# A hybrid mixer layer on eight cores: five instructions change places in stage two, and TensorE instead of VectorE computes a second quarter of the gate row

## The chip, the cores and the metric

One Trainium2 chip, all 8 cores, each with 256 of the 2048 tokens. The metric is device time in microseconds (us) of the slowest core. A core has TensorE (PE: matrix products into PSUM), VectorE (DVE), ScalarE (ACT), GpSimd (POOL), and SyncE (SP), which issues nearly all the loads. Each engine runs its own list of instructions in order; semaphores tie the lists together. No core sends anything to another.

## The reference, cut to what matters

```
mod = silu(c) @ w_ada + b_ada                  # 1024 -> 3 * 1024
shift, scale, gate = split(mod, 3)
h = layer_norm(x) * (1 + scale) + shift
xa, ga, u, v, gb = split(h @ w_in)             # 512 columns each
ya = pool_mixer(xa, w_pool, pool_scale) * silu(ga)      # window averages 2, 4, 8, 16, less xa, times w_pool
yb = gelu(u) * (w_sgu @ layer_norm(gelu(v)) + b_sgu) * silu(gb)     # in chunks of 128 tokens, 4 heads
y = concat(ya, yb) @ w_out
z = 2 ** 0.25 * x + gate * y
out = layer_norm(z) * ln_g + ln_b
```

All is float32. Every core computes the whole of `mod` for itself, from its own copy of `w_ada`.

## The kernel before, in words

**Products.** A float32 weight or activation is split into a high part (rounded to the fast fp32r type, by ACT) and a low part (the float less the high part, by DVE). A product is then three fast matmuls: high*high, high*low, low*high (`product`, lines 822 to 826).

**Stage one** takes the eight row blocks of `w_in` for v, u, gb and ga (k = 0 to 7). For each, DVE sums two rows of `w_ada` against silu(c) (`column_sum`, line 604; silu(c) lies spread in `c_row`), which gives shift and scale, splits the weights (`low_a`, line 575), and PE accumulates.

**Stage two** has twelve units of 512 KB of weights, `w_b`. Units 0 to 3 are the xa products; units 4 to 11 the rows of `w_out`, of which 4 to 7 are multiplied through all five output pieces at once, and 8 to 11 piece by piece, so that the pieces end one after the other. For each unit ACT makes the high part (`high_b`, line 428) and DVE the low part (`low_b`, line 580). Units 8 and 9 need the split of the pooled half of y, pair 0 (`y_low_of(0)`, line 706), units 10 and 11 that of pair 1 (`y_low_of(1)`). Between these splits DVE does the statistics of v (`v_stats_of`, lines 638 to 640), the offset of its normalisation (`v_offset_of`, line 645), the SGU's gates and products with PSUM (`sgu_bias`, `y_sgu`, line 673), the two narrow pooling windows (`pool_narrow_groups`, lines 687 to 693), the output of the pooling branch (`y_pool`, line 700) and the gate columns. GpSimd raises v's variance to the power -0.5 (line 376), masks w_sgu with a select (line 380), and sums the two wide pooling windows (lines 366 to 372).

**The gate row** has 1024 columns. Six of its eight blocks of 128 are summed by DVE (`gate_of`, pairs 0 to 2, two blocks of 128x1024 each), and turned to rows by PE (`gate_as_rows`, a transpose of a broadcast column). The last 256 columns are multiplied by PE in four strips of 32 columns of the array (`gate_strips`): silu(c) is broadcast to 32 columns as the weights, the `w_ada` tile is the moving side, and the four partial sums lie in four strips of PSUM bank 5. ACT copies them (line 549), DVE adds the bias to one row (line 806), and a product with ones adds the strips up.

**Orders.** All orders are written out by hand: SP's from line 315, ACT's from line 454, DVE's from line 743, PE's from line 851 on. The load queue is first in, first out. `load_m` (line 296) loads a 1 MB tile of `w_ada` into one of three slots; `GATES_AFTER` says behind which unit's load each of the four gate tiles is asked for. `load_b` (line 313) waits for the splits that free its slot.

**The end.** For each of five output pieces DVE multiplies by the gate row (line 716), adds x (line 717) and takes statistics (line 720); then the last normalisation and the stores.

Of the kernel before, what the change touches and what calls it, by code (L numbers as in the profile page):

```python
# [19 lines left out]
ALU = mybir.AluOpType  # L20
# [5 lines left out]
P = 128  # L26
# [4 lines left out]
G = 4  # L31
PAIRS = G // 2
# [22 lines left out]
PIECEWISE = OUT_LAST  # L55
LN_POOL = 2 * P
M_SLOTS = 3
STRIPS, STRIP = 4, 32
GATES_AFTER = (1, 5, 7, 10)
SMALLS = 2 * G * P + G * HALO + G  # L60

GATE_PAIRS, GATE_PAIRS_DVE = KT // 2, KT // 2 - 1
QUARTER = D // 4
V_C, V_MOD, V_GATE, V_SCALE = 0, KT, 3 * KT, 3 * KT + 2 * GATE_PAIRS_DVE
V_LN_G, V_LN_B, V_ROWS = V_SCALE + G, V_SCALE + 2 * G, V_SCALE + 3 * G

# [17 lines left out]
def hybrid_layer(nc, x, x_halo, mods, mods_first, w_a, w_a_halves, w_b, vectors, rows, smalls, out):  # L85
# [3 lines left out]
    with ExitStack() as ctx:  # L89
# [35 lines left out]
        gate_sums, gatec = sb("gate_sums", [P, 2 * GATE_PAIRS_DVE]), sb("gate_cols", [P, 2 * GATE_PAIRS_DVE])  # L125
        gate_bias = sb("b_gate_row", [1, QUARTER])
# [12 lines left out]

        y = xT[:, :, :].rearrange("p k t -> p (k t)")[:, 0:KT * TOKENS].rearrange("p (k t) -> p k t", k=KT)
        z, gateB = xn, pooled[:, :, :].rearrange("p g t -> p (g t)")
        gate_parts = ug[:, 0, 0:QUARTER]
        LN_SLOT = KT % M_SLOTS + 1 - M_SLOTS
        lngB, lnbB = mF[:, LN_SLOT, 0, :], mF[:, LN_SLOT, 1, :]
        assert LN_SLOT == (KT + 1) % M_SLOTS and LN_SLOT != (KT + 3) % M_SLOTS
# [139 lines left out]
        @block.sync  # L286
        def _(sp):
            def load_m(i):
                if i >= M_SLOTS:
                    before = i - M_SLOTS  # L290
                    if before < KT:
                        sp.wait_ge(mod_summed, 2 * (before + 1))
                    else:
                        assert before - KT < GATE_PAIRS_DVE
                        sp.wait_ge(gate_summed, 2 * (before - KT + 1))
                sp.dma_start(mF[:, i % M_SLOTS, :, :], mods[i]).then_inc(m_landed[i % M_SLOTS], 16)

            def load_a(k):
                if k >= A_LAND:
                    wait_split_a(sp, k - A_LAND)  # L300
                if k in A_HALVES:
                    for half in range(2):
                        cut, rows_in = slice(half * D, (half + 1) * D), w_a_halves[2 * A_HALVES.index(k) + half]
                        sp.dma_start(a_land(k)[:, cut], rows_in).then_inc(a_landed[k % A_LAND][half], 16)
                else:
                    sp.dma_start(a_land(k), w_a[k]).then_inc(a_landed[k % A_LAND][0], 16)

            def load_b(n):
                if n >= B_SLOTS:
# [12 lines left out]
            load_b(0)  # L322
            load_b(1)
            sp.dma_start(small[:, :], smalls).then_inc(small_landed, 16)
            assert GATES_AFTER[0] == 1
            load_m(KT)
            for n in range(2, B_UNITS):
                load_b(n)
                for pair, unit in enumerate(GATES_AFTER):
                    if unit == n:  # L330
                        load_m(KT + pair)
            sp.wait_ge(gate_summed, 4)
            for i, row in enumerate((lngB, lnbB)):
                cut = slice(HALF + i * D, HALF + (i + 1) * D)
                sp.dma_start(row, rows[:, cut].broadcast_to([P, D])).then_inc(ln_landed, 16)
            for ready, nth, j, first, last in ((z_ready, 1, 0, 0, HALF), (z_ready, 2, 0, HALF, D), (z_last, 1, 1, 0, HALF),
                                               (z_last, 2, 1, HALF, D - LN_POOL), (z_last_pool, 1, 1, D - LN_POOL, D)):
                sp.wait_ge(ready, nth)
                sp.dma_start(out_tiles[j][:, first:last], z[:, j, first:last]).then_inc(out_stored, 16)
            sp.wait_ge(out_stored, 5 * 16)  # L340
# [71 lines left out]
        def _(act):  # L412
# [97 lines left out]
            act.wait_ge(gb_done, 1)  # L510
            for pair in range(PAIRS):
                nc.scalar.activation(sgb[:, pair, :], bank[:, GB_BANK + pair, :], ACT.Silu).then_inc(gb_silu, 1)
            v_norm_of(0)
            high_b(2)
            v_norm_of(1)
            act.wait_ge(a_done, KT)
            for pair in range(PAIRS):
# [3 lines left out]
            def copy_xa(nth):  # L521
# [23 lines left out]
            high_b(11)  # L545
            act.wait_ge(gate_rows, 1)
            nc.scalar.activation(gateB[:, half_cols(0)], bank[:, GATE_BANKS[0], :], ACT.Copy).then_inc(gate_ready, 1)
            act.wait_ge(gate_strips_done, 1)
            nc.scalar.activation(gate_parts, bank[:, STRIPS_BANK, 0:QUARTER], ACT.Copy).then_inc(gate_parts_ready, 1)
            act.wait_ge(gate_rows, 2)  # L550
            nc.scalar.activation(gateB[:, HALF:HALF + QUARTER], bank[:, GATE_BANKS[1], 0:QUARTER], ACT.Copy)
            nc.scalar.activation(gateB[:, HALF + QUARTER:], bank[:, GATE_BANKS[1], QUARTER:], ACT.Copy, scale=1.0 / STRIP)\
                .then_inc(gate_ready, 1)

            def z_times_rstd(j, cut, bias):
# [13 lines left out]
        def _(dve):  # L569
# [48 lines left out]
            def gate_cols_of(first, last):  # L618
                dve.wait_ge(gate_summed, last)
                vec.tensor_tensor(gatec[:, first:last], gate_sums[:, first:last], cols[:, V_GATE + first:V_GATE + last],  # L620
                                  ALU.add).then_inc(gatec_ready, 1)

            def h_float_of(k):
                wait_copied(dve, k)
# [129 lines left out]
            for k in range(KT):  # L754
# [12 lines left out]
                for part in range(1, A_PARTS[k]):  # L767
                    low_a(k, part)
            v_stats_of(0)
            v_stats_of(1)  # L770
            low_b(0)
            v_offset_of(0)
            low_b(1)
            v_offset_of(1)
# [9 lines left out]
            low_b(4)  # L784
            y_low_of(3)
            low_b(5)
            pool_narrow_groups()
            low_b(6)
            low_b(7)
            gate_of(1, 0)  # L790
            low_b(8)
            gate_of(1, 1)
            gate_cols_of(0, G)
            low_b(9)
            for pair in range(PAIRS):
                y_pool(pair)
            y_low_of(0)
            low_b(10)
            y_low_of(1)
            low_b(11)  # L800
            for part in range(2):
                gate_of(2, part)
            gate_cols_of(G, 2 * GATE_PAIRS_DVE)
            dve.wait_ge(gate_parts_ready, 1)
            dve.wait_ge(b_gate_landed, 16)
            vec.scalar_tensor_tensor(out=gate_parts[0:1, :], in0=gate_bias[:, :], scalar=float(STRIP), in1=gate_parts[0:1, :],
# [12 lines left out]
        def _(pe):  # L819
# [147 lines left out]

            def gate_strips():  # L970

                pe.wait_ge(gb_silu, PAIRS)
                wait_landed_m(pe, KT + GATE_PAIRS_DVE)
                tile = mF[:, (KT + GATE_PAIRS_DVE) % M_SLOTS, :, :].rearrange("p s d -> p (s d)")
                for k in range(KT):
                    i = k % STRIPS
                    last = mm(bank[i * STRIP:(i + 1) * STRIP, STRIPS_BANK, 0:QUARTER],
                              csilu[:, k:k + 1].broadcast_to([P, STRIP]), tile[:, k * QUARTER:(k + 1) * QUARTER],
                              start=(k < STRIPS), stop=(k >= STRIPS), skip_group_check=True)
                last.then_inc(gate_strips_done, 1)  # L980

            def gate_as_rows(half):

                pe.wait_ge(gatec_ready, half + 1)
                if half == 0:
                    pe.wait_ge(ya_ready, G)
                for i in range(half * G, min(half * G + G, 2 * GATE_PAIRS_DVE)):
                    last = as_rows(bank[:, GATE_BANKS[half], i % G * P:(i % G + 1) * P], gatec[:, i:i + 1])
                if half == 1:
                    pe.wait_ge(gate_bias_added, 1)  # L990
                    last = mm(bank[:, GATE_BANKS[1], QUARTER:], ones[:, :], gate_parts, start=True, stop=True)
                last.then_inc(gate_rows, 1)

            pe.wait_ge(bias_ready, 1)
            for n in range(OUT_FIRST, OUT_LAST):
# [6 lines left out]
                last.then_inc(b_done, 1)  # L1002
                if n == OUT_LAST - 2:
                    pool_product()
            for piece in range(len(OUT_PIECES)):
                for n in range(PIECEWISE, B_UNITS):
                    if piece == 0:
                        pe.wait_ge(y_low, 3 + (n - PIECEWISE) // 2)
                        if n == B_UNITS - 1:
                            gate_as_rows(0)  # L1010
                            gate_strips()
                        wait_split_b(pe, n)
                    last = out_product(n, piece, start=False, stop=(n == B_UNITS - 1))
                    if piece == 1 and n == PIECEWISE + 1:
# [57 lines left out]
```

## Time and profile before

| | |
|---|---|
| runs shown | 120.77, 122.99, 125.7 us; median 122.99 |
| profiled execution | 121.54 us; spans of the cores 117.7 to 119.8 us |
| slowest core | core 6, span 119.8 us |
| busy in that span | DVE 102.5 us (86%), PE 98.2 (82%), ACT 60.8 (51%), POOL 24.2 (20%) |
| chain that ended last | DVE 50%, DMA 22%, PE 12%, ACT 7%, issue 3% |
| loads | 30.01 MB read from HBM, mean 260 GB/s over the span |

Times are counted from the span's start on core 6. A row of a timeline merges neighbours of one kind and gives start, length, engine, line, operation, out<-in, shapes and number; in brackets the engine's idle time before it and what ended that. The chain of waits goes back from the last instruction, at each step to what released it. Most plain float32 matmuls show as two records.

### The profile page before, as it was taken

To read this page: it belongs to the slowest core of one execution; us is meant where nothing else is said; L and a number is where in the kernel's file an instruction comes from. 1 tells how busy PE (TensorE), PEld (TensorE's weight loads), DVE (VectorE), ACT (ScalarE), POOL (GpSimd) and SP (SyncE) were. 2 spreads that over 40 slices of the span, in tenths; PEclk is the share of its full clock that TensorE was granted. 3 is DMA by queue.
4 is the path that set the end of the run, shared out by engine and by line. 5 is a ranking of instruction groups with operands and counts; after the bars stand their busy time and mean duration, and the time that the engine had idled before them with its cause. 6 is when DMAs were issued, how large, how long until landed. Compare 5 with 4: busy or idle time off the path is not lost.

```text
span 119.8 us, 1790 instructions; the slowest of 8 cores (117.7 to 119.8 us)
## 1 busy us (share of the span) xinstructions
PE 98.2 (82%) x637; PEld 85.5 (71%) x637; DVE 102.5 (86%) x201; ACT 60.8 (51%) x107; POOL 24.2 (20%) x32
## 2 busy tenths in 40 slices
PE   0193948959999999999999799999989989999100
PEld 0161927949797989897979789999868856889000
DVE  0196097979999999899999989999999999979991
ACT  0537749282626080808379999957660063204010
POOL 2023100000000000000001820599800000006970
PEclk9999999999999999999999999999999999999985
DMA  2899999999999999999999999998993460000224
GB/s 46 192 356 304 319 346 323 298 353 347 345 356 334 347 339 342 350 335 327 355 316 327 353 346 317 309 315 308 338 306 149 115 238 5 0 0 0 88 88 175
DMA packets 6580, 31.17 MB, mean 260 GB/s; under 512 B 752, under 2 KB 1051, under 8 KB 4396
## 3 DMA queue, kind: packets, MB, share of 16 engines
q1 hardware_dynamic: 6224, 29.99, 75.0%
q10 hardware_dynamic: 348, 1.07, 3.3%
q8 instruction: 5, 0.08, 0.3%
q14 instruction: 3, 0.02, 0.1%
HBM read 30.01 MB, written 1.05 MB: 259 GB/s over the span
## 4 chain that ended last, share of the span: by engine, by line
DVE 50%; DMA 22%; PE 12%; ACT 7%; issue 3%; ACTq 1%; DVEq 1%
DMA w_float<-in_w_a 12%; DVE w_ada L604 12%; DMA w_ada<-in_mods_first 11%; DVE w_low L575 9%; DVE w_low L580 8%; ACT w_high L418 4%; PE banks L824 3%; DVE y_low L706 3%; PE banks L826 3%; PE banks L825 3%; DVE x_norm L717 2%; DVE x_norm L729 2%; DVE gate_b L716 2%; ACT h_high L437 2%; DVE gate_b L673 1%
## 5 line engine op out<-in xcount | busy, mean ns | idle before, releaser
L824 PE MATMUL banks<-h_high,w_high 128*128 128x256 f32 (+1 forms) x128 | 36.8, 288 | 0.7 <-DVE w_low L580 0.7
L826 PE MATMUL banks<-h_high,w_low 128*128 128x256 f32 (+1 forms) x128 | 36.1, 282 | 0.0
L825 PE MATMUL banks<-h_low,w_high 128*128 128x256 f32 (+1 forms) x128 | 36.1, 282 | 0.0
L604 DVE SCALAR_TENSOR_TENSOR w_ada<-w_ada,c_row 128x1024 f32<-128x1024 f32 x22 | 26.1, 1219 | 3.5 <-DMA w_ada<-in_mods_first 3.5
L418 ACT ACTIVATE w_high<-w_float 128x512 fp32r<-128x512 f32 (+1 forms) x26 | 17.9, 721 | 16.6 <-DMA w_float<-in_w_a 13.9
L824 PEld LDWEIGHTS banks<-h_high,w_high 128*128 128x128 f32 x128 | 24.2, 189 | 2.3 <-issue 1.1
L825 PEld LDWEIGHTS banks<-h_low,w_high 128*128 128x128 f32 x128 | 24.1, 189 | 0.3 <-issue 0.2
L826 PEld LDWEIGHTS banks<-h_high,w_low 128*128 128x128 f32 x128 | 24.1, 189 | 0.0
L575 DVE TENSOR_TENSOR w_low<-w_float,w_high 128x512 fp32r<-128x512 f32 (+1 forms) x26 | 20.9, 812 | 1.4 <-ACT w_high L418 1.1
L824 PE MATMUL banks<-w_high,y_high 128*128 128x512 f32 (+1 forms) x40 | 14.8, 370 | 1.1 <-DVE y_low L706 0.5
L580 DVE TENSOR_TENSOR w_low<-w_float,w_high 128x1024 fp32r<-128x1024 f32 x12 | 15.1, 1264 | 0.3 <-ACT w_high L428 0.3
L825 PE MATMUL banks<-w_low,y_high 128*128 128x512 f32 (+1 forms) x40 | 14.0, 349 | 0.0
L826 PE MATMUL banks<-w_high,y_low 128*128 128x512 f32 (+1 forms) x40 | 14.0, 349 | 0.0
L376 POOL TENSOR_TENSOR v_rstd<-v_var_eps,minus_half 128x4 f32<-128x4 f32 x2 | 2.9, 1470 | 53.2 <-DVE v_var_eps L640 53.2
L428 ACT ACTIVATE w_high<-w_float 128x1024 fp32r<-128x1024 f32 x12 | 12.6, 1059 | 1.6 <-DMA w_float<-in_w_b 1.6
L824 PEld LDWEIGHTS banks<-w_high,y_high 128*128 128x128 f32 x40 | 7.5, 188 | 3.3 <-DVE y_low L706 1.2
L831 PE MATMUL banks<-w_high,h_high 128*128 128x512 f32 x16 | 5.7, 434 | 4.0 <-ACT h_high L437 2.7
L437 ACT ACTIVATE h_high<-x_norm_turned,mod_cols 128x272 fp32r<-128x272 f32 x8 | 4.9, 612 | 7.3 <-DVE mod_cols L611 7.3
L826 PEld LDWEIGHTS banks<-w_high,y_low 128*128 128x128 f32 x40 | 7.5, 189 | 1.1
L825 PEld LDWEIGHTS banks<-w_low,y_high 128*128 128x128 f32 x40 | 7.5, 188 | 1.0
L445 ACT ACTIVATE y_high<-x_norm_turned 128x512 fp32r<-128x512 f32 x4 | 2.5, 631 | 7.7 <-DVE x_norm_turned L700 6.3
L831 PEld LDWEIGHTS banks<-w_high,h_high 128*128 128x128 f32 x16 | 2.4, 188 | 5.6 <-issue 4.0
(110 smaller groups left out, 140.5 us busy)
## 6 DMA issues: line engine op xcount, KB each, us to landing
w_ada<-in_mods SPq DMA_DIRECT2D x11, 1024.0 KB, 14.3
w_float<-in_w_a SPq DMA_DIRECT2D x6, 1024.0 KB, 13.8
w_float<-in_w_b SPq DMA_DIRECT2D x12, 512.0 KB, 10.2
w_float<-in_w_a_halves SPq DMA_DIRECT2D x4, 512.0 KB, 13.3
w_ada<-in_rows SPq DMA_DIRECT2D x2, 512.0 KB, 4.6
out<-x_norm SPq DMA_DIRECT2D x3, 256.0 KB, 2.0
sgu_pool_count_keep<-in_smalls SPq DMA_DIRECT2D x1, 546.0 KB, 11.7
x<-in_x SPq DMA_DIRECT2D x1, 512.0 KB, 5.7
```

The costliest lines, as they stand in the source:

```text
L376: gp.tensor_tensor(vrs[:, j, :], vve[:, j, :], minus_half[:, :], ALU.pow).then_inc(v_rstd, 1)
L418: nc.scalar.activation(a_split(k)[0][:, cut], a_land(k)[:, cut], ACT.Copy).then_inc(w_high, 1)
L428: nc.scalar.activation(b_split(n)[0], b_land(n), ACT.Copy).then_inc(w_high, 1)
L437: nc.scalar.activation(hH[:, k, :], xT[:, k, :], ACT.Identity, bias=modc[:, k, 0:1], scale=modc[:, k, 1:2])\
L575: vec.tensor_tensor(low, a_land(k)[:, part_cols(k, part)], high.bitcast(F32), ALU.subtract).then_inc(w_low, 1)
L580: vec.tensor_tensor(low, b_land(n), high.bitcast(F32), ALU.subtract).then_inc(w_low, 1)
L604: vec.scalar_tensor_tensor(out=block_of, in0=block_of, scalar=1.0, in1=c_row[:, :], op0=ALU.mult, op1=ALU.mult, accum_out=total).then_inc( ...
L706: vec.tensor_tensor(pair_of(yL, pair), pair_of(y, pair), pair_of(yH, pair).bitcast(F32), ALU.subtract)\
L824: mm(to, sh, mh, start=start, stop=False, **check)
L825: mm(to, sh, ml, start=False, stop=False, **check)
L826: return mm(to, sl, mh, start=False, stop=stop, **check)
L831: last = mm(bank[:, V_BANK + j, :], h[:, k, tile_cols(j)], w[:, 0:HALF], start=start, stop=stop)
```

## The change

- In SP's order, the gate tile 0 of `w_ada` (number 8) is asked for behind unit 2 of `w_b`, not behind unit 1.
- In ACT's order, `high_b(2)` comes ahead of `v_norm_of(0)`.
- In DVE's order, `low_b(0)` comes ahead of `v_stats_of(1)`, `low_b(6)` ahead of `pool_narrow_groups`, and `low_b(9)` behind `y_pool` and `y_low_of(0)`.
- DVE sums four blocks of the gate row instead of six: the sums of pair 2 go, behind `low_b(11)`, with their bias addition.
- PE multiplies the last 512 columns instead of 256, from two tiles of `w_ada`: rows 0 to 511 behind the pool product, rows 512 to 1023 at the old place. The copy and the bias row become 512 wide; the second half of the gate row is now one product with ones of 512 columns instead of two transposes and one of 256.
- The gate row lies in `c_row` instead of `pooled_less_x`.

```
-GATES_AFTER = (1, 5, 7, 10)
+GATES_AFTER = (2, 5, 7, 10)
-GATE_PAIRS, GATE_PAIRS_DVE = KT // 2, KT // 2 - 1
+GATE_PAIRS, GATE_PAIRS_DVE = KT // 2, KT // 4
...
-        z, gateB = xn, pooled[:, :, :].rearrange("p g t -> p (g t)")
-        gate_parts = ug[:, 0, 0:QUARTER]
+        z, gateB = xn, c_row
+        gate_parts = ug[:, 0, :]
...
+            high_b(2)
             v_norm_of(0)
-            high_b(2)
             v_norm_of(1)
...
-            act.wait_ge(gate_strips_done, 1)
-            nc.scalar.activation(gate_parts, bank[:, STRIPS_BANK, 0:QUARTER], ACT.Copy).then_inc(gate_parts_ready, 1)
+            act.wait_ge(gate_strips_done, 2)
+            nc.scalar.activation(gate_parts, bank[:, STRIPS_BANK, :], ACT.Copy).then_inc(gate_parts_ready, 1)
             act.wait_ge(gate_rows, 2)
-            nc.scalar.activation(gateB[:, HALF:HALF + QUARTER], bank[:, GATE_BANKS[1], 0:QUARTER], ACT.Copy)
-            nc.scalar.activation(gateB[:, HALF + QUARTER:], bank[:, GATE_BANKS[1], QUARTER:], ACT.Copy, scale=1.0 / STRIP)\
+            nc.scalar.activation(gateB[:, half_cols(1)], bank[:, GATE_BANKS[1], :], ACT.Copy, scale=1.0 / STRIP)\
                 .then_inc(gate_ready, 1)
...
             v_stats_of(0)
+            low_b(0)
             v_stats_of(1)
-            low_b(0)
             v_offset_of(0)
             low_b(1)
             v_offset_of(1)
...
             low_b(5)
+            low_b(6)
             pool_narrow_groups()
-            low_b(6)
             low_b(7)
             gate_of(1, 0)
             low_b(8)
             gate_of(1, 1)
-            gate_cols_of(0, G)
-            low_b(9)
+            dve.wait_ge(gate_summed, KT // 2)
+            vec.tensor_tensor(gatec[:, :], gate_sums[:, :], cols[:, V_GATE:V_GATE + KT // 2], ALU.add).then_inc(gatec_ready, 1)
             for pair in range(PAIRS):
                 y_pool(pair)
             y_low_of(0)
+            low_b(9)
             low_b(10)
             y_low_of(1)
             low_b(11)
-            for part in range(2):
-                gate_of(2, part)
-            gate_cols_of(G, 2 * GATE_PAIRS_DVE)
...
-            def gate_strips():
-                pe.wait_ge(gb_silu, PAIRS)
-                wait_landed_m(pe, KT + GATE_PAIRS_DVE)
-                tile = mF[:, (KT + GATE_PAIRS_DVE) % M_SLOTS, :, :].rearrange("p s d -> p (s d)")
-                for k in range(KT):
-                    i = k % STRIPS
-                    last = mm(bank[i * STRIP:(i + 1) * STRIP, STRIPS_BANK, 0:QUARTER],
-                              csilu[:, k:k + 1].broadcast_to([P, STRIP]), tile[:, k * QUARTER:(k + 1) * QUARTER],
-                              start=(k < STRIPS), stop=(k >= STRIPS), skip_group_check=True)
+            def gate_strips(nth):
+                pair = GATE_PAIRS_DVE + nth
+                if nth == 0:
+                    pe.wait_ge(gb_silu, PAIRS)
+                wait_landed_m(pe, KT + pair)
+                tile = mF[:, (KT + pair) % M_SLOTS, :, :].rearrange("p s d -> p (s d)")
+                for i in range(STRIPS):
+                    k = nth * STRIPS + i
+                    last = mm(bank[i * STRIP:(i + 1) * STRIP, STRIPS_BANK, :], csilu[:, k:k + 1].broadcast_to([P, STRIP]),
+                              tile[:, half_cols(i)], start=(nth == 0), stop=(nth == 1), skip_group_check=True)
                 last.then_inc(gate_strips_done, 1)
...
-                if half == 1:
+                else:
                     pe.wait_ge(gate_bias_added, 1)
-                    last = mm(bank[:, GATE_BANKS[1], QUARTER:], ones[:, :], gate_parts, start=True, stop=True)
+                    last = mm(bank[:, GATE_BANKS[1], :], ones[:, :], gate_parts, start=True, stop=True)
...
                 if n == OUT_LAST - 2:
                     pool_product()
+                    gate_strips(0)
...
                         if n == B_UNITS - 1:
                             gate_as_rows(0)
-                            gate_strips()
+                            gate_strips(1)
```

## Rows read from the trace of the kernel before

**Rows 1.** Busy by stage: length, then PE, PEld, DVE, ACT, POOL, clock, DMA share, GB/s.

```profile
15.00:63.80 48.80, 44.80 (x315) 40.09 (x314) 46.10 (x83) 25.58 (x45) 0.00 (x0) 1.00 1.00 338
63.80:98.80 35.00, 33.31 (x218) 29.85 (x216) 34.30 (x70) 24.08 (x44) 13.74 (x11) 1.00 0.86 284
98.80:105.60 6.80, 6.78 (x43) 5.07 (x44) 5.87 (x10) 1.64 (x4) 0.00 (x0) 1.00 0.01 2
```

**Rows 2.** Chain of waits, in order of time: start, us, what held it.

```profile
71.19 0.86 PE banks L948 x2
...
98.16 0.61 DVE y_low L706
...
98.82 0.50 PE banks L824
...
100.23 1.00 PE banks L977 x16
...
103.52 0.22 PE banks L846 x2
103.74 0.43 PE banks L991 x2
```

**Rows 3.** DVE by line and shape, 62 us to the end: busy, mean ns, idle before.

```profile
L580 DVE TENSOR_TENSOR w_low<-w_float,w_high 128x1024 fp32r<-128x1024 f32 x12 | 15.1, 1264 | 0.3 <-ACT w_high L428 0.3
...
L706 DVE TENSOR_TENSOR y_low<-x_norm_turned,y_high 128x512 fp32r<-128x512 f32 x4 | 4.2, 1038 | 0.0
...
L716 DVE TENSOR_TENSOR gate_b<-banks,pooled_less_x 128x512 f32<-128x512 f32 x3 | 2.0, 682 | 0.8 <-PE banks L826 0.8
```

**Rows 4.** Timeline of DVE, the first of the two sums of pair 2.

```profile
99.82 1.22 DVE L604 SCALAR_TENSOR_TENSOR w_ada<-w_ada,c_row 128x1024 f32<-128x1024 f32 x1
```

**Rows 5.** Timeline of PE at the starts of units 6 and 8.

```profile
89.01 0.50 PE L824 MATMUL banks<-w_high,y_high 128*128 128x512 f32 x1 [0.48 <-DVE w_low L580]
...
97.09 0.50 PE L824 MATMUL banks<-w_high,y_high 128*128 128x512 f32 x1 [0.49 <-DVE y_low L706]
```

**Rows 6.** DMA issues of the page: KB of each, median us from issue to landing.

```profile
w_float<-in_w_b SPq DMA_DIRECT2D x12, 512.0 KB, 10.2
```

**Rows 7.** Timeline of SP: w_ada tile 8, then w_b units 2 to 5.

```profile
53.91 0.45 SPq L296 DMA_DIRECT2D w_ada<-in_mods  x1
58.01 6.89 SPq L313 DMA_DIRECT2D w_float<-in_w_b  x4
```

**Rows 8.** Timeline of DVE: low_b(0), the offsets and low_b(1), low_b(2).

```profile
66.57 1.22 DVE L580 TENSOR_TENSOR w_low<-w_float,w_high 128x1024 fp32r<-128x1024 f32 x1
67.71 0.15 DVE L645 SCALAR_TENSOR_TENSOR v_offset<-v_mean_var,v_rstd 128x4 f32<-128x4 f32 x1
67.78 1.22 DVE L580 TENSOR_TENSOR w_low<-w_float,w_high 128x1024 fp32r<-128x1024 f32 x1
68.92 0.59 DVE L645 SCALAR_TENSOR_TENSOR v_offset<-v_mean_var,v_rstd 128x4 f32<-128x4 f32 x1
...
71.05 1.22 DVE L580 TENSOR_TENSOR w_low<-w_float,w_high 128x1024 fp32r<-128x1024 f32 x1 [0.34 <-ACT w_high L428]
```

**Rows 9.** Timeline of GpSimd: the powers, the select, the first two window sums.

```profile
65.36 1.02 POOL L376 TENSOR_TENSOR v_rstd<-v_var_eps,minus_half 128x4 f32<-128x4 f32 x1 [52.83 <-DVE v_var_eps L640]
66.75 1.92 POOL L376 TENSOR_TENSOR v_rstd<-v_var_eps,minus_half 128x4 f32<-128x4 f32 x1 [0.37 <-DVE v_var_eps L640]
68.63 0.87 POOL L380 TENSOR_SCALAR_AFFINE_SELECT sgu_pool_count_keep<-sgu_pool_count_keep 128x512 f32<-128x512 f32 x1
76.01 1.67 POOL L366 TENSOR_TENSOR sum_a<-xa_over_window 128x540 f32<-128x540 f32 x1 [6.51 <-ACT xa_over_window L526]
77.76 1.43 POOL L366 TENSOR_TENSOR sum_b<-sum_a 128x536 f32<-128x536 f32 x1
```

**Rows 10.** Timeline of DVE: low_b(3), then y_sgu's first products.

```profile
75.52 1.22 DVE L580 TENSOR_TENSOR w_low<-w_float,w_high 128x1024 fp32r<-128x1024 f32 x1
76.66 0.87 DVE L673 SCALAR_TENSOR_TENSOR gate_b<-banks,vector_cols,sgu_bias 128x256 f32<-128x256 f32 x2
```

More of the change, by code:

```diff
@@ L57 @@
 M_SLOTS = 3
+GATE_PAIRS, GATE_PAIRS_DVE = KT // 2, KT // 4
 STRIPS, STRIP = 4, 32
-GATES_AFTER = (1, 5, 7, 10)
+GATES_AFTER = (2, 5, 7, 10)
 SMALLS = 2 * G * P + G * HALO + G
-GATE_PAIRS, GATE_PAIRS_DVE = KT // 2, KT // 2 - 1
-QUARTER = D // 4
-V_C, V_MOD, V_GATE, V_SCALE = 0, KT, 3 * KT, 3 * KT + 2 * GATE_PAIRS_DVE
+V_C, V_MOD, V_GATE, V_SCALE = 0, KT, 3 * KT, 3 * KT + KT // 2
 V_LN_G, V_LN_B, V_ROWS = V_SCALE + G, V_SCALE + 2 * G, V_SCALE + 3 * G
@@ L124, in hybrid_layer @@
         mod_sums, modc = sb("mod_sums", [P, KT, 2]), sb("mod_cols", [P, KT, 2])
-        gate_sums, gatec = sb("gate_sums", [P, 2 * GATE_PAIRS_DVE]), sb("gate_cols", [P, 2 * GATE_PAIRS_DVE])
-        gate_bias = sb("b_gate_row", [1, QUARTER])
+        gate_sums, gatec = sb("gate_sums", [P, KT // 2]), sb("gate_cols", [P, KT // 2])
+        gate_bias = sb("b_gate_row", [1, HALF])
         NX = TILES + 1
@@ L324, in _ @@
             sp.dma_start(small[:, :], smalls).then_inc(small_landed, 16)
-            assert GATES_AFTER[0] == 1
-            load_m(KT)
             for n in range(2, B_UNITS):
@@ L616, in gate_of @@
                 column_sum(KT + pair, part, gate_sums[:, at:at + 1], gate_summed)
[L618 to L621, printed above, removed]
             def h_float_of(k):
@@ L966, in pool_product @@
                         last.then_inc(pool_done, 1)
-            def gate_strips():
-                pe.wait_ge(gb_silu, PAIRS)
-                wait_landed_m(pe, KT + GATE_PAIRS_DVE)
-                tile = mF[:, (KT + GATE_PAIRS_DVE) % M_SLOTS, :, :].rearrange("p s d -> p (s d)")
-                for k in range(KT):
-                    i = k % STRIPS
-                    last = mm(bank[i * STRIP:(i + 1) * STRIP, STRIPS_BANK, 0:QUARTER],
-                              csilu[:, k:k + 1].broadcast_to([P, STRIP]), tile[:, k * QUARTER:(k + 1) * QUARTER],
-                              start=(k < STRIPS), stop=(k >= STRIPS), skip_group_check=True)
+            def gate_strips(nth):
[8 more added lines that the diff above has]
+                              tile[:, half_cols(i)], start=(nth == 0), stop=(nth == 1), skip_group_check=True)
                 last.then_inc(gate_strips_done, 1)
             def gate_as_rows(half):
-                pe.wait_ge(gatec_ready, half + 1)
                 if half == 0:
+                    pe.wait_ge(gatec_ready, 1)
                     pe.wait_ge(ya_ready, G)
-                for i in range(half * G, min(half * G + G, 2 * GATE_PAIRS_DVE)):
-                    last = as_rows(bank[:, GATE_BANKS[half], i % G * P:(i % G + 1) * P], gatec[:, i:i + 1])
-                if half == 1:
+                    for i in range(G):
+                        last = as_rows(bank[:, GATE_BANKS[0], i * P:(i + 1) * P], gatec[:, i:i + 1])
+                else:
                     pe.wait_ge(gate_bias_added, 1)
-                    last = mm(bank[:, GATE_BANKS[1], QUARTER:], ones[:, :], gate_parts, start=True, stop=True)
+                    last = mm(bank[:, GATE_BANKS[1], :], ones[:, :], gate_parts, start=True, stop=True)
                 last.then_inc(gate_rows, 1)
@@ L1034 @@
     shift_scale = wa[0:2].transpose(1, 2, 0, 3)
-    gates_dve = wa[2][0:2 * GATE_PAIRS_DVE].reshape(GATE_PAIRS_DVE, 2, P, D).transpose(0, 2, 1, 3)
-    gates_pe = w_ada[0][:, 3 * D - QUARTER:].reshape(KT, P, QUARTER).transpose(1, 0, 2).reshape(1, P, 2, D)
+    gates_dve = wa[2][0:KT // 2].reshape(GATE_PAIRS_DVE, 2, P, D).transpose(0, 2, 1, 3)
+    gates_pe = w_ada[0][:, 2 * D + HALF:].reshape(2, STRIPS, P, HALF).transpose(0, 2, 1, 3).reshape(2, P, 2, D)
     b_mod = b_ada[0, :2 * D].reshape(2, KT, P).transpose(1, 0, 2).reshape(2 * KT, P)
@@ L1044 @@
         "w_b": np.concatenate([xa_groups, wo[G:], wo[:G]]),
-        "vectors": np.concatenate([c.reshape(KT, P), b_mod, b_ada[0, 2 * D:3 * D - QUARTER].reshape(2 * GATE_PAIRS_DVE, P), pool_scale.reshape(G, P),
+        "vectors": np.concatenate([c.reshape(KT, P), b_mod, b_ada[0, 2 * D:2 * D + HALF].reshape(KT // 2, P), pool_scale.reshape(G, P),
                                    sgu_ln_g.reshape(G, P), sgu_ln_b.reshape(G, P)]),
         "rows": np.concatenate([b_sgu.reshape(1, -1),
-                                ln_g.reshape(1, -1), ln_b.reshape(1, -1), b_ada[:, 3 * D - QUARTER:]], axis=1),
+                                ln_g.reshape(1, -1), ln_b.reshape(1, -1), b_ada[:, 2 * D + HALF:]], axis=1),
     }
```

## The prediction, made before the changed kernel was run

> **What bounds the kernel now.** I read the windows by stage first, then the chain of waits, then the engines' timelines. From 15 to 63.8 us the load queue sets the pace, at 338 GB/s and a full DMA share; from there to 98.8 us VectorE (DVE) is busy for 34.30 of 35.00 us; then, for 6.8 us, TensorE (PE) for 6.78 [rows 1]. The chain says how they hand over: DVE's last split of y (y_low_of(1)) ends at 98.77, PE starts unit 10 at 98.82 on it and works without a pause [rows 2], and DVE, which had the first output piece early, waits 0.83 us on PE for the second [rows 3]. From there to the end DVE is alone on the path. So an edit pays or costs by what it does to (a) the moment of that split of y, (b) PE's 6.8 us between it and the second output piece, (c) DVE's tail. The sum is made on this execution, 121.54 us with a span of 119.8; it lies 1.45 below the median of the runs shown, 122.99, and 0.77 above the lowest.
>
> **The change, part by part.** A DVE row's time overlaps the next instruction by about 0.08, so a recorded 1.22 is 1.14 on the engine.
>
> *Two sums less on DVE.* Both removed column sums follow low_b(11), from 99.82, 1.14 each [rows 4]: 2.3 us. They stand in (b), where PE sets the end. Without them the bias row is next: PE's strips end 2.4 after unit 10's start, ScalarE copies 512 columns instead of 256, DVE adds 1x512 instead of 1x256. The nearest row for 512 elements is 0.68 [rows 3]; taken for both, the addition ends at 3.8, and the first output piece (three such operations) at 5.9; the second is in PSUM only at 6.8 [rows 1]. Gain 0, cover 0.9 us. PE wants the bias for its row product 4.7 after unit 10's start, 0.9 later than it is there.
>
> *TensorE's strips.* Eight products of 256 columns took 1.00 us [rows 2]: the four strips run together. Eight of 512, in two groups of four, keep the same columns for each strip in each group, so each group costs that 1.00 again. The bound above is four of 0.86 in a row, 3.4 us, from the one plain product of 512 columns [rows 2]; the bound below is 0.86, that product alone. I take 1.00, since strip and operand types stay. The second group stands where the one before stood: 0. The first is new, after the pool product and ahead of unit 7. Unit 8, behind it, waited 0.49 us for y_low, and unit 6 0.48 for low_b(6), a wait that goes with the new order [rows 5]; so the 1.00 is just covered, and by more if DVE is late. Both weight tiles land before, in the queue's old order.
>
> *The second half of the gate row.* Two transposes and a product of 256 columns, 0.22+0.43, become one of 512 columns, 0.86 [rows 2]: +0.21 on (b), all on the path. ScalarE's two copies of 256 become one of 512, hidden by PE's next products.
>
> *Loads.* SP asks for w_b(2) ahead of w_ada(8). Both reach a queue that is full at 338 GB/s, so w_b(2) lands a megabyte earlier, 3.1 us, and w_ada(8) half a megabyte later; the places behind stay. w_ada(8) is now asked for behind the wait of w_b(2), after 58.0 instead of at 53.91 [rows 7]. That costs nothing while the queue has work: the requests just ahead of it take 10.2 us to land [rows 6], past 58. Cost 0; if the queue ran dry, up to the 4 us of delay, which w_ada(8)'s reader after 72 us would still not see in full.
>
> *high_b(2) ahead of v_norm_of(0) on ScalarE.* DVE waited 0.34 for it at low_b(2) [rows 8]: gain 0.34. Queued behind it are both v_norm, which PE needs at its SGU product, after the second xa unit; ScalarE's sum up to there stays. Cost 0.
>
> *low_b(6) ahead of pool_narrow_groups, low_b(9) behind y_pool.* DVE's sum stays. PE no longer waits at unit 6, but unit 10 still hangs on the split of y: 0 on the path. pool_narrow_groups ends 1.1 later; its reader, the pool product, comes a whole unit after unit 6's start. low_b(9)'s reader, unit 9, comes after unit 8, which starts at 97 at the earliest [rows 5].
>
> *low_b(0) ahead of v_stats_of(1).* Here I expect the cost. GpSimd's power instruction (rstd of v) takes 1.02 beside the statistics and 1.92 beside low_b(0) [rows 8, 9]: it stands until low_b(0) has read, and ends 0.88 after low_b(0). It does not hold DVE in turn: low_b(1) runs beside its rest in the usual 1.22. In the new order v_stats_of(1) ends one low_b later, so the second power starts at 66.75+1.14 = 67.89, when DVE has just gone into low_b(1), 67.8 to 69.0. The power then ends at 69.0+0.88 = 69.9, and v_offset_of(1), which needs it, waits nearly 0.9 us. GpSimd's select follows the power at once and holds v_offset_of(1) as it did before: 0.59 instead of 0.15 [rows 8]. The select's own length lies between 0.50 (if low_b(1) held it until 69.0) and the 0.87 recorded [rows 9]; I take 0.65, between them. So v_offset_of(1) ends at 70.35 to 70.75, say 70.5, against 69.5: +1.0 (0.85 to 1.2).
>
> The Trainium skill, page "SBUF — State Buffer", section "Who interferes with whom", says that a DVE instruction with two SBUF inputs and a GpSimd instruction that reads SBUF exclude each other, and whichever is first holds the shared pair for its whole length. That GpSimd waits agrees with the 1.92; the whole length does not, as low_b(1) ran beside the power's last 0.8. By the page alone a power that starts first would hold low_b(1) for 1.0, and the sum would be the forecast's in either order, without the first rival below.
>
> *What follows from the delay.* With the 0.34 taken off, DVE is 0.65 late at low_b(3): 76.17 instead of 75.52. GpSimd's first window sum hangs on ScalarE and starts at 76.01 as before. Until now low_b(3) was first, and the sum ran behind it, beside y_sgu's products, which read PSUM [rows 9, 10]. Now the sum waits for a gate sum, goes first, and low_b(3) stands for the sum's length, 0.97 (what is left of the second, 77.76 to 79.19, after the DVE operation that it stood for until 78.21). Against that, y_low_of(2) gets free: GpSimd's third sum now falls beside y_sgu's second half. The splits of y average 1.04 where the last takes 0.61 plus overlap, and those of w 1.264 instead of 1.22 [rows 2, 3], some 1.9 us lost before; carried on in turns through GpSimd's short steps, I get 0.3 more than that. Bounds: 0, if DVE is first at 76, and 1.9, if the two long sums that now run free both fall on operations with two inputs.
>
> *Sum:* +1.0 -0.34 +0.3 +0.2 = +1.15 us. PE is ready for unit 10 at about 99.0 and its y at 99.7, so DVE stays the bound. 121.54+1.15 = **122.7**.
>
> **Rivals.**
>
> *No stall at v_offset_of(1)* (21%). The power starts some 0.02 us after DVE's small v_offset_of(0); if it reads between two DVE instructions, it runs its 1.02 while low_b(1) works: 121.54-0.34+0.2 = 121.4. For it: hundredths decide. Against: a DVE instruction begins 0.08 before the one ahead ends.
>
> *GpSimd's sums on the wrong side* (14%). All three long sums fall on operations with two inputs, low_b(3), y_sgu's last steps and y_low_of(2): 1.2-0.34+1.9+0.2 = +3.0, 124.5. It decides at 76.0, when low_b(3) starts behind GpSimd's first sum and the next two find no product from PSUM beside them. Against it: so far the engines take turns, and a lost turn is mostly got back.
>
> *The collisions go* (9%). New offsets keep DVE and GpSimd apart: the 1.9 and v_offset's 0.44 are saved, 121.54-2.3-0.34+0.2 = 119.1. Against it: GpSimd's chain is as long as before and DVE has no gap for it.
>
> *The strips do not run together at 512 columns* (4%). 2.4 more in each group, on the path in the second, less 0.7 of cover in the first: 122.7+2.4+1.7 = 126.8. Against it: operand shapes of the strips don't change but for the length.
>
> **How the numbers follow.** The forecast has 52%. 2%, 2.4 us, is about what a measurement of this kernel can tell from no change. The forecast and the first rival lie within it unless the spread of the runs (120.8 to 125.7) carries them out: within 2% 0.72, slower 0.17 (two rivals), faster 0.11 (the collisions, and some spread). The range goes from 120.4 (the first rival on the lowest run's level, 120.77-0.14, and 0.2 of spread) to 124.9 (the rival of 124.5, or the forecast on the median's level with 0.8 of spread).
>
> **What would show it.** Right: a second power near 2 us, beside low_b(1); some 0.9 us of idle DVE ahead of the second v_offset; no wait at low_b(2); unit 10 some 0.9 us later after the first v_stats (35.0 us now); 6.9 to 7.0 us from it to the second output piece; two strip groups of 1.0; DVE idle for over 2 us ahead of the bias row. Wrong: a second power of 1.0; unit 10 waiting for low_b(9) or PE's own work instead of y_low; GpSimd's sums at 0.97 and no DVE row lengthened.

## The result, and the profile after

The changed kernel takes **126.74 us** (median of 20 runs, 121.68 to 127.61; before 122.52, 120.77 to 126.15). In 11 of its 20 runs two or four of the cores had a mean granted clock of 0.83 to 0.84, and these took 126.71 to 127.61; the other nine took 121.68 to 123.01, and between undisturbed runs the change is **slower by 0.8%: ratio 1.0083, 95% interval 1.0047 to 1.0118**, 1.0 us. The forecast was +1.15 us and 122.7, with a range to 124.9: the difference came out near that, the time lies outside the range.

The profiled execution took 122.90 us, its slowest core again core 6, with a span of 121.2 us. Busy by stage, with the edges put where the same events lie (columns as in [rows 1]):

```profile
15.00:64.30 49.30, 45.91 (x314) 41.74 (x314) 45.44 (x83) 24.77 (x45) 0.00 (x0) 1.00 0.99 339
64.30:100.00 35.70, 34.27 (x226) 29.83 (x225) 34.44 (x70) 23.90 (x44) 14.48 (x11) 1.00 0.85 274
100.00:107.00 7.00, 7.00 (x34) 4.62 (x35) 3.79 (x6) 1.79 (x3) 0.00 (x0) 1.00 0.01 2
```

The middle stage has 34.44 us of VectorE work, nearly as before (34.30), and is 0.7 longer; the one behind it is 0.2 longer. The first v_stats starts 0.48 later than before on core 6. The change leaves stage one alone, and in either execution that start lies elsewhere on each core (61.3 to 63.8 us before, 61.5 to 64.3 after), so the 0.48 is not put down to the change. From there to the end of y_low_of(1) the eight cores took 34.98 to 36.05 us before and 35.67 to 35.71 after; core 6 34.98 and 35.67, 0.7 more.

The spread before is VectorE's wait for ScalarE at low_b(2): 0.33 to 1.39 us by core, 0.34 on core 6, 0.49 in the median. Without it every core took 34.64 to 34.68, so the new order adds 1.0 us on all eight and takes that wait away. On cores 1 and 3, which had waited for 1.12 and 1.39, y_low_of(1) even comes a little sooner.

The timeline of VectorE:

```profile
65.66 1.22 DVE L576 TENSOR_TENSOR w_low<-w_float,w_high 128x1024 fp32r<-128x1024 f32 x1
...
68.26 1.22 DVE L576 TENSOR_TENSOR w_low<-w_float,w_high 128x1024 fp32r<-128x1024 f32 x1
70.38 0.58 DVE L636 SCALAR_TENSOR_TENSOR v_offset<-v_mean_var,v_rstd 128x4 f32<-128x4 f32 x1 [0.90 <-POOL v_rstd L373]
...
72.09 1.21 DVE L576 TENSOR_TENSOR w_low<-w_float,w_high 128x1024 fp32r<-128x1024 f32 x1
...
76.55 2.09 DVE L576 TENSOR_TENSOR w_low<-w_float,w_high 128x1024 fp32r<-128x1024 f32 x1
...
81.59 0.70 DVE L697 TENSOR_TENSOR y_low<-x_norm_turned,y_high 128x512 fp32r<-128x512 f32 x1
...
103.08 0.68 DVE L795 SCALAR_TENSOR_TENSOR u_gelu<-b_gate_row,u_gelu 1x512 f32<-1x512 f32 x1 [2.01 <-ACT u_gelu L546]
...
106.96 0.69 DVE L707 TENSOR_TENSOR gate_b<-banks,c_row 128x512 f32<-128x512 f32 x1 [1.14 <-PE banks L815]
```

The timeline of GpSimd in the same stretch:

```profile
65.84 1.92 POOL L373 TENSOR_TENSOR v_rstd<-v_var_eps,minus_half 128x4 f32<-128x4 f32 x1 [53.15 <-DVE v_var_eps L631]
68.36 1.99 POOL L373 TENSOR_TENSOR v_rstd<-v_var_eps,minus_half 128x4 f32<-128x4 f32 x1 [0.60 <-DVE v_var_eps L631]
70.31 0.64 POOL L377 TENSOR_SCALAR_AFFINE_SELECT sgu_pool_count_keep<-sgu_pool_count_keep 128x512 f32<-128x512 f32 x1
76.43 1.13 POOL L363 TENSOR_TENSOR sum_a<-xa_over_window 128x540 f32<-128x540 f32 x1 [5.48 <-ACT xa_over_window L523]
```

Both powers now stand beside a low_b, 1.92 and 1.99, where the first took 1.02 before [rows 9]. VectorE waits 0.90 for the second, then 0.4 more behind the select, whose own length of 0.64 shows here, with nothing ahead of it. low_b(2) no longer waits (0.34 in [rows 8]). low_b(3) takes 2.09 and GpSimd's first sum runs in 1.13 in front of it, where before low_b(3) took 1.22 and the sum 1.67 [rows 9, 10]; in return y_low_of(2) takes 0.70.

The chain of waits across the hand-over (start, us, what held it):

```profile
99.26 0.70 DVE y_low L697
100.00 0.50 PE banks L813
...
101.39 0.99 PE banks L968 x8
...
104.67 0.86 PE banks L981 x2
```

And TensorE's timeline at the starts of units 4 and 10:

```profile
84.07 0.47 PE L813 MATMUL banks<-w_high,y_high 128*128 128x512 f32 x1 [1.08 <-issue]
...
100.00 0.50 PE L813 MATMUL banks<-w_high,y_high 128*128 128x512 f32 x1 [0.15 <-DVE y_low L697]
```

The second strip group takes 0.99, the product with ones 0.86. Unit 10 still starts on y_low_of(1), but TensorE was idle for 0.15 us only, so it too was nearly the bound.

### The profile page after: what moved, and what is told of

It is laid out like the page before. It is cut to its first block, busy times and chain, and to the rows that moved or that the text cites. A ratio compares the mean times of both kernels' runs of the same rounds, so it can differ in the third digit from the quotient of the medians.

```text
span 121.2 us, 1780 instructions; the slowest of 8 cores (118.5 to 121.2 us)
## 1 busy us (share of the span) xinstructions
PE 100.6 (83%) x635; PEld 86.9 (72%) x635; DVE 100.6 (83%) x196; ACT 60.6 (50%) x106; POOL 24.9 (21%) x32
## 4 chain that ended last, share of the span: by engine, by line
DVE 39%; DMA 34%; PE 9%; ACT 6%; issue 4%; POOL 2%; ACTq 1%; DVEq 1%
DMA w_float<-in_w_a 24%; DMA w_ada<-in_mods_first 10%; DVE w_low L576 9%; DVE w_ada L600 7%; DVE w_low L571 5%; ACT w_high L415 4%; DVE y_low L697 3%; PE banks L813 2%; DVE x_norm L708 2%; PE banks L815 2%; PE banks L814 2%; DVE x_norm L720 2%; DVE gate_b L707 2%; POOL v_rstd L373 2%; ACT h_high L434 1%
## 5 line engine op out<-in xcount | busy, mean ns | idle before, releaser
L600 DVE SCALAR_TENSOR_TENSOR w_ada<-w_ada,c_row 128x1024 f32<-128x1024 f32 x20 | 23.8, 1218 | 2.6 <-DMA w_ada<-in_mods_first 2.6
L576 DVE TENSOR_TENSOR w_low<-w_float,w_high 128x1024 fp32r<-128x1024 f32 x12 | 16.4, 1382 | 0.0
L373 POOL TENSOR_TENSOR v_rstd<-v_var_eps,minus_half 128x4 f32<-128x4 f32 x2 | 3.9, 1958 | 53.7 <-DVE v_var_eps L631 53.7
L389 POOL TENSOR_TENSOR z_rstd<-z_var_eps,minus_half 128x1 f32<-128x1 f32 x2 | 1.9, 971 | 22.8 <-DVE z_var_eps L716 22.8
```

The source lines that it names most:

```text
L373: gp.tensor_tensor(vrs[:, j, :], vve[:, j, :], minus_half[:, :], ALU.pow).then_inc(v_rstd, 1)
L576: vec.tensor_tensor(low, b_land(n), high.bitcast(F32), ALU.subtract).then_inc(w_low, 1)
L600: vec.scalar_tensor_tensor(out=block_of, in0=block_of, scalar=1.0, in1=c_row[:, :], op0=ALU.mult, op1=ALU.mult, accum_out=total).then_inc( ...
```

## The experiments

Theory 1: VectorE bounds stage two, and its wait for the power instruction, brought about by low_b(0), is what costs. Theory 2: TensorE's added strip group costs. Theory 3 came after the first four runs: where the granted clock is low, TensorE bounds stage two, and only what adds to TensorE counts. I use two measures on each core: from the first v_stats to the end of the last y_low, and from there to the second multiplication by the gate row, both read as starts and ends in VectorE's timeline; medians are over the eight cores.

### One edit at a time

**low_b(0) put back** in the changed kernel:

```
             v_stats_of(0)
-            low_b(0)
             v_stats_of(1)
+            low_b(0)
```

> The changed kernel with low_b(0) put back behind v_stats_of(1); all else as changed. Theory 1 (the power instruction of GpSimd collides with low_b(1), and VectorE waits for it): powers of 1.0 and 1.9 us as before, no idle 0.9 us at the second v_offset, no wait at low_b(2); 34.8 to 34.9 us from the first v_stats to unit 10 (35.03 before, 35.73 changed); ratio to the kernel before 0.998 to 1.001. Theory 2 (TensorE's added strip group delays unit 10): still 35.6 or more, ratio 1.006 to 1.008.

**low_b(0) alone** in the kernel before (the same lines the other way round):

> The kernel before with this one edit, low_b(0) ahead of v_stats_of(1). Theory 1: 0.9 us of idle VectorE at the second v_offset, the 0.34 wait at low_b(2) swallowed by it; 35.6 to 35.8 us from the first v_stats to unit 10, ratio 1.004 to 1.007. Theory 2: 35.0, ratio 1.000.

**The five orders alone**, with strips of 256 columns and six sums:

```
-GATES_AFTER = (1, 5, 7, 10)
+GATES_AFTER = (2, 5, 7, 10)
...
+            high_b(2)
             v_norm_of(0)
-            high_b(2)
... (low_b(0), low_b(6) and low_b(9) in the places of the changed kernel)
```

> The kernel before with all five orders but the strips of 256 columns and six sums on VectorE. Theory 1: 35.6 to 35.7 us to unit 10, 6.8 us from there to the second output piece as before, ratio 1.004 to 1.006. Theory 2: 35.0 or less, since TensorE has no added work, ratio 0.997 to 1.000.

**The strips of 512 columns alone**, with the five orders of before:

> The changed strips of 512 columns with the orders of the kernel before. Theory 1: 35.0 to 35.1 us to unit 10 (the added group fits into TensorE's waits of 0.48 and 0.49), 6.9 to 7.0 us from there to the second output piece, ratio 1.001 to 1.002. Theory 2: 35.6 or more, ratio 1.006 to 1.008.

Measured, all four on one chip against the same runs of the kernel before:

| kernel | ratio, 95% interval | second v_offset waits | v_stats to second piece |
|---|---|---|---|
| low_b(0) put back (512 columns) | 1.0100, 1.0026 to 1.0174 | 0 | 44.65 us |
| low_b(0) alone (256) | 1.0019, 0.9974 to 1.0063 | 0.90 | 43.24 |
| five orders alone (256) | 1.0023, 0.9972 to 1.0074 | 0.90 | 43.45 |
| 512 columns alone | 1.0041, 1.0006 to 1.0076 | 0 | 44.59 |

The cause of the wait came out as theory 1 has it. In the timeline of low_b(0) alone, VectorE:

```profile
69.75 0.15 DVE L645 SCALAR_TENSOR_TENSOR v_offset<-v_mean_var,v_rstd 128x4 f32<-128x4 f32 x1
71.94 0.58 DVE L645 SCALAR_TENSOR_TENSOR v_offset<-v_mean_var,v_rstd 128x4 f32<-128x4 f32 x1 [0.90 <-POOL v_rstd L376]
```

and GpSimd with low_b(0) put back:

```profile
67.08 1.03 POOL L373 TENSOR_TENSOR v_rstd<-v_var_eps,minus_half 128x4 f32<-128x4 f32 x1 [53.89 <-DVE v_var_eps L631]
68.47 1.92 POOL L373 TENSOR_TENSOR v_rstd<-v_var_eps,minus_half 128x4 f32<-128x4 f32 x1 [0.36 <-DVE v_var_eps L631]
```

One line's place makes the 0.90 come and go, on all eight cores. But its price did not come out: the two kernels with the wait are within their interval of the kernel before, and those without it, but with 512 columns, are slower. Theory 1's ratio for the first kernel (0.998 to 1.001) missed, and so did its stretch to the end of y_low_of(1) in three of the four: 36.66, 36.64 and 35.75 us for the first, third and fourth, where 34.8 to 34.9, 35.6 to 35.7 and 35.0 to 35.1 were expected. Theory 2's ratios all meet the measured intervals. The windows of these runs show what was different. Here the five orders alone, core 2, and the 512 columns alone, core 1 (columns as in [rows 1]):

```profile
15.00:64.00 49.00, 47.50 (x299) 44.96 (x299) 45.36 (x82) 24.66 (x43) 0.00 (x0) 0.86 0.99 337
64.00:94.00 30.00, 30.00 (x191) 28.27 (x191) 26.62 (x56) 22.45 (x42) 14.71 (x11) 0.81 0.89 298
```

```profile
64.00:94.00 30.00, 30.00 (x190) 28.21 (x190) 28.09 (x58) 22.45 (x42) 13.39 (x11) 0.81 0.90 303
```

The granted clock is 0.81 of the 2.4 GHz level in stage two, after a stretch in which TensorE was busy for 47.50 of 49.00 us at a mean of 0.86; in the profiled executions before and after it was 1.00 ([rows 1] and the rows of the result). TensorE is now busy for 30.00 of 30.00 us and VectorE, at 26.62 and 28.09, has slack: its 0.90 us are absorbed, while the strips and the wider product add 1.1 to 1.4 us to the time to the second piece (44.65 and 44.59 against 43.24 and 43.45).

The Trainium skill, page "TensorE: Matmul & The Clock Gate", section "Seeing it yourself", tells of a limit that takes the clock of a whole die to 13/16 of 2.4 GHz, which is 0.81. The 0.81 of these rows agrees; the 1.00 of the profiled executions of the same program shows that it need not come.
### On two more chips

**The kernels before and after once more**, unchanged:

> The kernel before as a control, ratio 0.998 to 1.002. Theory 1: 35.0 us from the first v_stats to the end of y_low_of(1), 6.8 from there to the second output piece. Theory 3, at a clock of about 0.87: 35.5 to 36.5 and 6.8, with TensorE without a pause from the first xa unit on.

> The changed kernel once more, to see it beside other kernels on one chip. Theory 1 (VectorE's wait for the power instruction sets the loss): 35.7 us from the first v_stats to the end of y_low_of(1) where the granted clock is 0.97 or more, ratio 1.006 to 1.010. Theory 3 (where the granted clock is about 0.87, TensorE is the bound in stage two, the wait is hidden behind it, and the added strip group and the wider row product are what costs): there 0.9 us of idle VectorE as well, but low_b waits are hidden; ratio 1.008 to 1.012, the same as with low_b(0) put back.

**v_offset_of(1) behind the gates** in the changed kernel:

```
             low_b(1)
-            v_offset_of(1)
             for pair in range(PAIRS):
                 gb_gate(pair)
+            v_offset_of(1)
```

> The changed kernel with v_offset_of(1) behind the two gb_gate products on VectorE, so that something stands between low_b(1) and the wait for the power. Theory 1, clock 0.97 or more: no idle stretch at the second v_offset, 0.5 to 0.9 us less to the end of y_low_of(1) than the changed kernel (34.8 to 35.2), ratio 1.001 to 1.004. Theory 2 or 3 (TensorE is the bound): the idle stretch goes, the time stays within 0.1% of the changed kernel's.

**One gate sum later**, on the kernel before with four of the orders:

```
-            gate_of(1, 1)
-            gate_cols_of(0, G)
...
             low_b(11)
+            gate_of(1, 1)
+            gate_cols_of(0, G)
             for part in range(2):
                 gate_of(2, part)
...
-                            gate_as_rows(0)
                             gate_strips()
...
+                if piece == 0:
+                    gate_as_rows(0)
```

> The kernel before (strips of 256 columns, six sums on VectorE) with the four orders that leave low_b(0) where it was, and with one gate sum more, gate_of(1, 1), moved behind low_b(11); the first half of the gate row is turned to rows behind the first output piece and the second half one product later, and VectorE waits for the last normalisation's rows only where it reads them. Theory 1, clock 0.97 or more: y_low_of(1) ends 1.3 us earlier (33.7 us after the first v_stats), VectorE's tail starts 0.8 to 1.1 earlier, ratio 0.991 to 0.994. Theory 3, clock about 0.87: TensorE's work is the same as before, so only its waits can go, ratio 0.995 to 1.000.

The clock was 0.84 to 0.89 on all cores, and the runs were too few for an interval. Medians: before 125.82 (the control 125.75), after 126.44, offset later 126.49, sum later 125.85. From the first v_stats to the second piece: before 43.39, after 45.09, offset later 45.11, sum later 44.27. Moving the offset took away the whole idle stretch (0.90 to 0) and left the time to the second piece where it was (45.09 and 45.11), as theory 3 has it. The changed kernel's 126.44 against 125.82, 0.5%, is less than that theory's 0.8 to 1.2%. Its 6.8 us from y_low_of(1) to the second piece in the kernel before missed too: there it took 7.23 to 8.41 by core, so that TensorE binds in the hand-over as well.

Four more, the last of them new: **the four orders** without low_b(0), 256 columns.

> The changed kernel with low_b(0) put back, once more. Theory 1 holds where VectorE bounds stage two (granted clock 0.97 or more): 34.8 to 35.0 us from the first v_stats to the end of y_low_of(1), 7.0 from there to the second output piece, ratio 0.998 to 1.002. Theory 3 holds where the clock is about 0.87: 36 to 37 and 7.6 to 8.5, ratio 1.004 to 1.010.

> The changed kernel with v_offset_of(1) behind the gb_gate products, once more. Clock 0.97 or more, theory 1: 34.8 to 35.2 us to the end of y_low_of(1), ratio 1.000 to 1.004. Clock about 0.87, theory 3: within 0.1% of the changed kernel's ratio of about 1.005.

> The kernel before (strips of 256 columns, six sums on VectorE) with the four orders that leave low_b(0) behind v_stats_of(1). Clock 0.97 or more, theory 1: no idle stretch, no wait at low_b(2), 34.6 to 34.8 us to the end of y_low_of(1), 6.8 from there on, ratio 0.995 to 0.998. Clock about 0.87, theory 3: 0.998 to 1.001.

> The four orders and one gate sum more behind low_b(11), once more. Clock 0.97 or more: y_low_of(1) ends 33.5 to 33.8 us after the first v_stats, 7.27 from there to the second output piece as at the lower clock (VectorE's own sum), ratio 0.992 to 0.995. Clock about 0.87: 0.998 to 1.002.

A third chip, again with clocks of 0.87 to 0.94. Ratios: low_b(0) put back 1.0084 (1.0039 to 1.0129), offset later 1.0053 (1.0012 to 1.0094), four orders 1.0033 (0.9985 to 1.0081), sum later 1.0090 (1.0035 to 1.0144). The first three lie where theory 3 has them or within their interval of it; again the kernels with 512 columns are the slower ones. The fourth missed: with TensorE late, y_low_of(1) comes no earlier, and the third sum behind it costs in full. From y_low_of(1) to the second piece it took 7.27 us on every core and no wait, VectorE's own sum, where the four orders took 6.84. So no version beat the kernel before, at this clock; none of them was seen at the full one.

### TensorE relieved, so that VectorE binds at any clock

What was still open: whether the wait costs its length where VectorE is the bound. Four kernels leave out the high times low matmul of each xa and output product in stage two, a third of the matmuls of these products:

```
-            def product(to, sh, sl, mh, ml, start, stop, **check):
+            def product(to, sh, sl, mh, ml, start, stop, lean=False, **check):
                 mm(to, sh, mh, start=start, stop=False, **check)
-                mm(to, sh, ml, start=False, stop=False, **check)
+                if not lean:
+                    mm(to, sh, ml, start=False, stop=False, **check)
... (lean=True in xa_unit and out_product)
```

> The kernel before with the second of the three matmuls of each product in stage two left out (high part of the one side with the low part of the other, in the xa units and the output products), so that TensorE has a third less to do there. Theory 1: VectorE bounds stage two whatever the clock: 34.6 to 35.1 us from the first v_stats to the end of y_low_of(1).

> The same lean kernel before with low_b(0) ahead of v_stats_of(1) and nothing else. Theory 1: 0.9 us of idle VectorE at the second v_offset, no wait at low_b(2), and 0.5 to 0.8 us more than l_before to the end of y_low_of(1). Theories 2 and 3: within 0.1 us of l_before.

> The lean changed kernel. Theory 1: 0.6 to 0.8 us more than l_before to the end of y_low_of(1), 35.3 to 35.8 us, although TensorE is far from its bound. Theories 2 and 3: within 0.1 us of l_before, as TensorE no longer binds.

> The lean changed kernel with low_b(0) put back behind v_stats_of(1). Theory 1: no idle stretch, 0.2 to 0.4 us less than l_before and 0.9 to 1.1 us less than l_after to the end of y_low_of(1). Theories 2 and 3: the same as l_after.

From the first v_stats to the end of y_low_of(1), all eight cores: lean before 35.05 to 36.29, less its wait at low_b(2) (0.43 to 1.65) 34.61 to 34.65; lean low_b(0) alone 35.49 to 35.68; lean after 35.65 to 35.73; lean with low_b(0) put back 34.69 to 34.73. VectorE's timeline of the last two, each on its slowest core, first the lean changed kernel:

```profile
65.18 0.87 DVE L629 BATCH_NORM_STATS2 v_stats<-v_gelu 128x6 f32<-128x128 f32 x4 [1.20 <-ACT v_gelu L501]
...
71.31 0.58 DVE L636 SCALAR_TENSOR_TENSOR v_offset<-v_mean_var,v_rstd 128x4 f32<-128x4 f32 x1 [0.90 <-POOL v_rstd L373]
...
100.23 0.68 DVE L697 TENSOR_TENSOR y_low<-x_norm_turned,y_high 128x512 fp32r<-128x512 f32 x1
```

and with low_b(0) put back:

```profile
64.88 0.87 DVE L629 BATCH_NORM_STATS2 v_stats<-v_gelu 128x6 f32<-128x128 f32 x4 [0.71 <-ACT v_gelu L501]
...
70.02 0.59 DVE L636 SCALAR_TENSOR_TENSOR v_offset<-v_mean_var,v_rstd 128x4 f32<-128x4 f32 x1
...
98.90 0.68 DVE L697 TENSOR_TENSOR y_low<-x_norm_turned,y_high 128x512 fp32r<-128x512 f32 x1
```

100.23+0.68-65.18 = 35.73, and 98.90+0.68-64.88 = 34.70: 1.0 us for the place of one line. Up to y_low_of(1) theory 1 holds where VectorE binds, and the 1.0 is that of the full kernel at full clock (35.67 to 35.71 against 34.64 to 34.68 without the wait at low_b(2)). The lean changed kernel's 35.65 to 35.73 is the full one's 35.67 to 35.71 at full clock, although TensorE has a third less to do: the added strip group had no part in that delay, and for this stretch theory 2 falls. The 0.5 to 0.8 us expected of low_b(0) alone over lean before was not met on the medians (35.64 against 35.27), because lean before waited for 0.63 at low_b(2) in the median, longer than the 0.34 I had taken; without that wait it is 1.0.

The whole time of the lean kernels does not show this microsecond: 122.58 us for the changed one and 122.81 with low_b(0) put back, one run each. Six cores of the first took 5.75 to 5.91 us from y_low_of(1) to the second piece, which came 41.41 to 41.64 after the first v_stats; three cores of the second took 5.73 to 5.75, and there it came after 40.45, 1.0 sooner. But the other five cores of the second needed 7.15 to 7.94 for this hand-over. Here two cores of it, with low_b(0) put back, core 0 and then core 3 (columns as in [rows 1]):

```profile
97.00:101.00 4.00, 4.00 (x15) 1.71 (x16) 0.94 (x1) 0.73 (x2) 0.00 (x0) 0.50 0.00 0
```

```profile
97.00:101.00 4.00, 3.50 (x20) 1.99 (x20) 2.21 (x4) 1.20 (x2) 0.00 (x0) 1.00 0.02 8
```

On core 0 the granted clock was 0.50, the 1.2 GHz level, after TensorE had waited for 1.27, 0.49 and 0.46 us at units 8 to 10, and its strip group took 1.86 us instead of 0.99. Core 3 waited for 1.36, 0.49 and 0.94 and kept 1.00; what decides this is not shown.

## Why the prediction was right and where it failed

**Right.** The second power beside low_b(1), 1.9 to 2.0; 0.90 us of idle VectorE ahead of the second v_offset, then the select: forecast +1.0 at v_offset_of(1), measured from the first v_stats 5.72 before and 6.69 after, +0.97. The 0.34 at low_b(2) went. low_b(3) lost its turn, as worked out, and y_low_of(2) got free. The hand-over to the second piece got 0.18 longer (6.84 to 7.02; forecast 0.2), with the strip groups at 1.0, the product at 0.86 and 2.0 us of idle VectorE ahead of the bias row. Sum 0.70+0.18 = 0.9 us against 1.15, the ratio 1.0083 against 1.0095.

**Mis-sized terms.** The 0.34 at low_b(2) was the wait of core 6 alone, where the median was 0.49: over the eight cores the stretch to y_low_of(1) grew by 0.55 in the median (35.14 to 35.69), so that the 0.70 is in part the luck of core 6 being the slowest both times. GpSimd's sums: +0.3 forecast, 0.70-(0.97-0.34) = under 0.1 measured. What low_b(3) loses is got back more fully than I carried on; cores 1, 5 and 7 kept the old turns and came out at the same 35.68 to 35.71. The cover of the first strip group: "PE is ready for unit 10 at about 99.0 and its y at 99.7", 0.7 us, was 0.15 by the timeline. TensorE did not keep the waits it had at units 6 and 8: unit 4 begins at 84.07, after the late low_b(4) and 1.08 of waiting, and from there it works without a pause up to unit 10.

**The step that failed** is the last one of the sum, "so DVE stays the bound", and with it the 121.54 that the sum was added to, as both were carried into the range. They were read from one execution in which the clock was 1.00 throughout the stage, and the first group's 1.00 us was costed at nothing for it. The runs shown reached 125.7, and I took that as spread to be added at the ends, 0.2 and 0.8, instead of asking what in it changes the bound.

Eight of the 20 runs before took 125.34 to 126.15, and eleven of the 20 after 126.71 to 127.61. In those eleven the cores with the low clock had spans of 123.8 to 125.9 us, while cores at 0.96 and more had 118.1 to 121.3 in all runs. So most of the miss is the level, about 5 us between the clocks, and not what the change costs. Where such a clock was traced, on three other chips at 0.81 to 0.87 in stage two, TensorE is the bound there, the added TensorE time counts almost in full (1.1 to 1.4 us to the second piece), and the wait of VectorE counts nothing; the kernel before is at 124.4 to 125.8 us in the median on them. That it was so in the eleven runs is inferred, as none of them was traced.

That the median fell among the eleven is in part luck: with two fewer of them it would have been about 123.0, inside the range. Whether the change makes the low clock more frequent is not shown: 11 long runs against 8. A rival "TensorE's clock is lower, and it binds", with the high end of the runs plus 1.2 us, would have put the upper end at 125.7+1.2 = 126.9 and held the time. What decides which clock an execution gets was not tried and stays open.

**VectorE and GpSimd at SBUF.** What a power that starts first would do was not seen; a low_b came first wherever the two met. GpSimd's first window sum held VectorE for its whole length: low_b(3), which came behind it, took 2.09 instead of 1.22. The Trainium skill's page "SBUF — State Buffer", section "SBUF: two separate sides", has it so: of a VectorE instruction with two SBUF inputs and a GpSimd one that reads SBUF, the first to start keeps the shared pair for the whole instruction. The power, which had waited, does not agree: low_b(1) ran in its usual 1.22 beside the last 0.9 of it [rows 8, 9].

## What to carry to other kernels

When two engines are within a few per cent of each other in a stage (34.30 and 33.31 of 35.00 us here), make the sum twice, once with each of them as the bound: an edit that trades work from one to the other can cost on both sides. A small operation on GpSimd in a chain out of VectorE and back cost 1.02 us here beside the statistics, which read one input from SBUF; beside a low_b, which reads two, it cost 1.92 to 1.99, and where VectorE needed the result next it stood still for 0.9 of that. And what one core waited for (0.34) is not what the others do (0.33 to 1.39). The clock of one profiled execution, too, is not that of all: where TensorE's work grows, a range needs the case in which the clock is lower and TensorE binds.

## What the runs showed of the hardware

The same kind of program ran at a mean granted clock of 0.97 to 0.98 per core in the two profiled executions of the result and of 0.85 to 0.94 on three other chips, where stage two of the slowest cores had 0.81 to 0.87; the kernel before took 121.54 us in the one and 123.4 to 126.7 in the other. In the runs of the result the clock fell for two or four cores at a time, 0 and 1, 2 and 3, 4 and 5 or 6 and 7, each pair together. A power of four elements per partition takes 1.02 us on GpSimd and loses 0.9 to a two-input VectorE instruction that has begun 0.1 to 0.2 us earlier, but does not hold the next one.
